# Stick-breaking attention: score units and turned tiles taken from the last key down, divided where the scan is divided

### What does this kernel compute?

```python
def stick_breaking_mixer(q, k, v, pos):
    def block(args):
        qb, qpos = args
        z = jnp.einsum('bqhd,bshd->bhqs', qb, k).astype(jnp.float32) * D_HEAD ** -0.5
        causal = (pos[None, :] < qpos[:, None])[None, None]
        sp = jnp.where(causal, jax.nn.softplus(z), 0.0)
        tail = lax.cumsum(sp, axis=3, reverse=True)
        a = jnp.exp(jnp.where(causal, z - tail, -jnp.inf))
        return jnp.einsum('bhqs,bshd->bqhd', a.astype(v.dtype), v)
```

### What was edited?

For the upper block a step has units of 1024, 520 and 520 keys in place of three of 688; both blocks now take their units from the last key down. The first scan of an upper step waits for its first unit alone, and the second scan for all of them. From step 4 on the groups of four tiles are turned from the last key down, with the 16 meta keys last as before. Tiles over 1040 keys, and all real tiles of the lower block, wait for the first scan alone; the others for the second.

```diff
+def stick_units(g):
+    n = group_keys(g)
+    return [(a, b) for a, b in ((NKEY - HALF, NKEY), (HALF // 2 + N_META // 2, NKEY - HALF), (0, HALF // 2 + N_META // 2)) if b <= n]
+
+def falling_groups(g):
+    return [tiles for tiles in tile_groups(g)[-2::-1]] + [[0]]
...
+    RISING = 4
...
-        units += [(s, c0, c1) for c0, c1 in score_units(g)]
+        units += [(s, c0, c1) for c0, c1 in stick_units(g)]
...
-    tr = Transposes([tile_groups(g) for g, _ in steps])
+    tr = Transposes([falling_groups(g) if s >= RISING else tile_groups(g) for s, (g, _) in enumerate(steps)])
...
+    firsts = [bs[0] for bs in tr.by_step if bs]
...
-            pe.wait_ge(scanned, w + 1)
+            if tiles[0] > HALF // P or steps[w][0] == 0 and tiles != [0]:
+                pe.wait_ge(upper_done, w + 1)
+            else:
+                pe.wait_ge(scanned, w + 1)
...
-                                           turned(b)[:, P * i:P * i + P], start=tiles[0] == 1 and i == 0, stop=k == 0)
+                                           turned(b)[:, P * i:P * i + P], start=b in firsts and i == 0, stop=k == 0)
...
-            dve.wait_ge(act_unit, first_unit[s + 1])
+            dve.wait_ge(act_unit, first_unit[s] + 1 if steps[s][0] == 1 else first_unit[s + 1])
             nc.vector.tensor_tensor_scan(upper[:, ::-1], upper[:, ::-1], hidden[:, ::-1], 1.0,
                                          ALU.mult, ALU.max).then_inc(upper_done, 1)
             dve.wait_ge(upper_done, s + 1)
+            dve.wait_ge(act_unit, first_unit[s + 1])
```

### What does the profiler show before the change?

One profiled execution on the slowest core, in us unless ns is written; L12 is line 12 of the kernel. 1 busy time (PEld: TensorE's weight loads), 2 busy tenths in 40 slices (PEclk: granted clock), 3 DMA queues, 4 the chain that ended last, 5 costly groups with the idle time before them and its releaser, 6 DMA issues. The chain is left out here.

```text
span 725.5 us, 11557 instructions; the slowest of 8 cores (711.7 to 725.5 us)
## 1 busy us (share of the span) xinstructions
PE 631.1 (87%) x4427; PEld 564.1 (78%) x4427; DVE 422.0 (58%) x707; ACT 344.2 (47%) x657; POOL 80.3 (11%) x49
## 2 busy tenths in 40 slices
PE   2968999988859999999999995999578989999695
PEld 1967999987848989996888874778466879887584
DVE  4562565557536554999999734576644535443343
ACT  4442665566545551344441133566445747556141
POOL 0000000000011210112016322020130410000000
PEclk9987999999978999999999997999999999999798
DMA  8999587434140642123137686999400200000351
GB/s 219 257 212 257 178 227 221 129 105 150 45 137 16 145 133 94 54 94 123 65 100 203 183 198 130 225 292 175 119 2 0 89 30 2 1 2 2 91 228 58
DMA packets 92789, 90.50 MB, mean 125 GB/s; under 512 B 8927, under 2 KB 82063, under 8 KB 91326
## 3 DMA queue, kind: packets, MB, share of 16 engines
q1 hardware_dynamic: 92734, 89.76, 44.6%
HBM read 66.18 MB, written 22.50 MB: 122 GB/s over the span
## 5 line engine op out<-in xcount | busy, mean ns | idle before, releaser
L465 PE MATMUL p_ps<-h_hi 128*128 128x256 f32 (+1 forms) x240 | 73.4, 306 | 12.7 <-DVE p_stage L669 6.8
L465 PE MATMUL p_ps<-h_lo,h_hi 128*128 128x256 f32 (+1 forms) x240 | 71.4, 297 | 0.0
L1574 DVE TENSOR_TENSOR_SCAN m_rem<-m_rem,key_raw 128x1024 f32<-128x1024 f32 x16 | 36.6, 2287 | 59.0 <-ACT m_rem L1527 59.0
L465 PE MATMUL p_ps<-h_hi,h_lo 128*128 128x256 f32 (+1 forms) x240 | 70.7, 295 | 0.0
L465 PEld LDWEIGHTS p_ps<-h_hi 128*128 128x128 f32 x240 | 48.4, 202 | 14.1 <-issue 10.7
L974 PE MATMUL b_ps<-h_hi,m_w_hi 128*128 128x416 f32 (+1 forms) x160 | 56.6, 354 | 0.4 <-DVE m_stage L1203 0.4
L1156 DVE TENSOR_SCALAR_CACHE_REDUCE plain_ki<-plain_first_keys,b_mids 128x2064 f16<-128x2064 f32 x24 | 56.5, 2354 | 0.0
L974 PE MATMUL b_ps<-h_lo,m_w_hi 128*128 128x416 f32 (+1 forms) x160 | 56.4, 352 | 0.0
L974 PE MATMUL b_ps<-h_hi,m_w_lo 128*128 128x416 f32 (+1 forms) x160 | 56.3, 352 | 0.0
L974 PE MATMUL b_ps<-m_w_hi,h_hi 128*128 128x512 f32 (+1 forms) x136 | 53.4, 393 | 1.3 <-DVE m_stage L1203 1.3
L974 PE MATMUL b_ps<-m_w_lo,h_hi 128*128 128x512 f32 (+1 forms) x136 | 54.0, 397 | 0.0
(11 more groups left out here) (255 smaller groups left out, 1516.1 us busy)
## 6 DMA issues: line engine op xcount, KB each, us to landing
p_xt<-in_x SPq DMA_DIRECT2D x16, 512.0 KB, 5.7
plain_h_hi<-in_w_own SPq DMA_DIRECT2D x15, 512.0 KB, 5.9
plain_h_lo<-in_w_own SPq DMA_DIRECT2D x15, 512.0 KB, 6.2
s_k_c<-m_stage SPq DMA_DIRECT2D x32, 208.0 KB, 2.4
h_hi<-s_k_c SPq DMA_DIRECT2D x12, 516.0 KB, 18.8
key_raw<-in_w_key SPq DMA_DIRECT2D x8, 512.0 KB, 4.0
s_v_c<-plain_h_lo SPq DMA_DIRECT2D x16, 256.0 KB, 3.1
plain_h_lo<-s_v_c SPq DMA_DIRECT2D x16, 256.0 KB, 3.5
```

The costliest lines, as they stand in the source:

```text
L465: ins = nc.tensor.matmul(out, w, h, start=k == 0 and j == 0, stop=k == KT - 1 and j == 2)
L1574: nc.vector.tensor_tensor_scan(upper[:, ::-1], upper[:, ::-1], hidden[:, ::-1], 1.0, ALU.mult, ALU.max).then_inc(upper_done, 1)
```

### How fast was the old version?

| | us |
|---|---|
| time, median of 3 runs | 723.35 (720.73 to 725.88) |
| time of the profiled execution | 727.35 |
| its span, slowest core (core 2) | 725.5 |
| spans of the other cores | 711.7 to 719.0 |
| PE / DVE / ACT / POOL busy, core 2 | 631.1 / 422.0 / 344.2 / 80.3 |
| the scans of the last 1024 keys (L1574), 16 | 36.6 busy, first at 426.0, last at 531.2 |

### What was expected?

TensorE was taken as busiest, with the gate load and the VectorE chain at the tail as fixed waits setting when parts end: 723.35 - 3.9 + 3.9 - 0 = about 723.3 us; predicted 723.2 us, between 719.5 and 727.0.

### Faster or slower?

The kernel now needs 0.54% more time.

The changed kernel took 728.88 us (median of 13 runs, 726.06 to 730.42), against 724.49 us for the kernel before in the same comparison: ratio 1.0054, 95% interval 1.0032 to 1.0076. It is about 4 us slower. The profiled execution took 729.23 us; its slowest core, core 4, has a span of 727.4 us.

The account below looks back on a forecast made before the run.

Parts of the forecast that it names:

- The change removes TensorE's wait for the second scan: Stick-breaking sweep: TensorE's four waits for the lower scan, 5.6 us in all, are what the change can remove directly.
- the 3.9 us read from the slowest core's waits in the middle: Middle of the sweep, before the gate stall: the part of the 5.6 us by which TensorE would arrive earlier.
- The gate load comes no earlier: Gate load issued at 516.38 us behind other loads: ScalarE's wait takes back the 3.9 us, sweep goes on at same time.
- the 9.7 us forecast: ScalarE's wait for the gate load, 5.82 us before, expected to grow to about 9.7 us.
- At the tail the transposes start up to 1.70 us earlier, the copies do not: Sweep's tail: eight transposes start earlier, but bank copies start at 537.30 us either way behind ScalarE and VectorE; gain 0.
- The moved sigmoids cost nothing: Upper steps on ScalarE: new sigmoids take 2.24 us per step against 2.23 us, so no cost.
- The strongest way to slower: Score banks held longer (2.5 us) and clock falling longer at gate stall (1 to 2 us): 727.5 us; over 1% slower: 0.04.

### Why was the prediction wrong?

The prediction was no change, 723.2 us within 719.5 to 727.0. The kernel took 728.88 us, 0.54% more than before (95% interval 0.32 to 0.76%), which is out of the range.

**The main cause of the loss is TensorE's clock, brought down in the tail of the sweep and again behind it by the last eight transposes of the sweep, which now start earlier.** The measure here is the mean of the eight cores' spans over the timed runs. Putting only those transposes back behind the second scan took it from 719.7 to 717.6 us (-2.2 ± 1.2), where the kernel before has 717.0. Putting only them early into the kernel before took it from 717.0 to 718.9 us (+1.9 ± 1.2). That is about 2 of the 2.8 us, but the size is loose: the second difference is clear of 0 however the runs are counted, the first is not (-1.4 ± 1.8 us with a run more). The profiles show it more sharply. From the last but one transpose of the 16 meta keys to the last instruction, 21 of the 48 profiled cores with these transposes late, between two and four cores of each profile, take 188.4 to 189.2 us, and all 32 with them early take 190.7 us or more. With the change, cores 1, 4 and 6 take 194.8 to 194.9 us: the clock falls to its lower level for 6.8 us in the tail itself, so that the next stage starts 8.9 to 9.0 us behind that transpose and not 7.94, and falls again 17 us behind the next stage's start. The other five take 191.2 to 192.4 us, with a fall behind the sweep alone, as four cores of the kernel before do (191.0 to 192.3). So what the early start takes away is the group of fast cores. The fall 14 to 18 us behind the sweep's end, on 30 of 32 cores against 23 of 48, is the later and weaker mark of it.

Point by point:

- *The change removes TensorE's wait for the second scan, 5.6 us.* Right: the wait is gone from the profile. But ScalarE reached the gate load only 1.7 us earlier on the mean of the cores, not the 3.9 us read from the slowest core's waits in the middle. One part of the difference was measured: the first transposes start 0.6 us later, since the longer first units hold the score banks in steps 0 and 1; with the old units in those steps ScalarE reached the gate load another 1.2 us sooner.
- *The gate load comes no earlier, so what is saved is waited again, and the sweep goes on at the same time.* The mechanism was right: the wait grew from 3.7 to 6.6 us on the mean of the cores. The 9.8 us on the slowest core, next to the 9.7 us forecast, is luck: it is another core than the one the forecast was read from. "At the same time" was not quite: the gate sigmoid started at 97.6 us after the first score against 96.4 us, though at 95.9 and 96.0 us in two other kernels with nearly the same sweep, so that this 1.2 us is not settled as a cost of the change. From the gate sigmoid to the sweep's end every profile with the gate load in its old place and the early waits has 19.0 to 19.1 us, the kernel before 18.1 us. A longer wait in front of that part does cost: with the gate load later, its gate sigmoid 2.8 us later, the kernel before had a mean of the cores 5.3 us higher.
- *At the tail the transposes start up to 1.70 us earlier, the copies do not: gain there 0.* **This is the step that failed.** The copies do start right behind ScalarE's high part of the gated output as before, and where the clock stays up the sweep's tail is as long to 0.01 us (7.94 us). But the step counted only when things start, and took an early start without a taker to be free. The transposes ran 1.4 us earlier and left one idle time of 2.36 us behind them, and on three of eight cores the clock fell right there: their tail took 8.9 to 9.0 us, and they lost about 6.3 us up to the last instruction against cores whose clock stays up. The runs show about 2 us in the mean of the cores where the step had 0.
- *The moved sigmoids cost nothing.* Right for ScalarE's time, 2.24 us against 2.23 us in an upper step. But the new units are not free by themselves: with them alone in the kernel before, the mean of the cores rose by 2.3 ± 1.4 us. ScalarE then reached the gate load 0.7 us later, where with the earlier waits added it came 1.7 us earlier.
- *The strongest way to slower: a score bank held 0.3 us longer in each of eight steps, and the clock falling for longer at the gate stall, 727.5 us.* It named the clock, but at the gate stall only and not as the likeliest case. With the gate load early, so that no stall was left, the changed kernel still took 1.0 us longer behind the sweep, and was level with the kernel before with the same early load (711.8 and 712.2 us, mean of the cores).

The Trainium skill says in TensorE: Matmul & The Clock Gate, section "What's actually happening", that the clock gate is set by how busy TensorE has been recently; the runs agree, and add that the same work and the same idle time (2.7 us) in another order are enough to turn it. In the section "A second HAM failure mode: psum-queue depth-cycling" the page tells of short idle times between groups of matmuls that make the clock swing again and again. The sweep's tail is like it only in that its idle times are short, the longest 2.36 us with the change and 1.70 us with the last transposes late; that bank cycling is what brings the clock down is not shown by any run here.

What stays open: the remaining 0.6 ± 1.2 us between the kernel before and the change with its last tiles late, which is not told from 0; how the 2.3 us of the new units alone and the waits that they make room for add up in the full change; and why the clock falls in the tail on some cores and only behind the sweep on others. No run here looks inside the clock's control.

### What carries over to other kernels?

Before a wait is removed, ask who takes what comes earlier: here the middle savings ended in front of a load that nothing moved, and the last in front of a copy that waited for another engine. An early start without a taker is not free on TensorE, since it changes where the engine is idle, and its clock can fall there and again in a later stage; compare the granted clock behind the change, stretch by stretch and on all cores, before blaming the stage that got slower. And the gate load was the larger prize: issuing it about 13 us earlier took the kernel before from 717.0 to 712.2 us in the mean of the cores, by moving one line.

### What did the runs show of the hardware?

TensorE's clock between its two levels (2.4 and 1.2 GHz) decides differences of this size: a stretch of 3.5 us at 0.51 of the clock behind the sweep did 10 matmuls where a core at full clock got through 21, and with a second, longer fall some 130 us behind the sweep the difference was 2.6 to 3.8 us on the cores of the kernel before, and with a fall of 6.8 us in the tail besides it was about 6.3 us. Whether it falls differs from core to core in one execution of one program (4 of 8 cores before), which is one reason why cores that do the same work have spans of 711.7 to 725.5 us.

The small scan of 128x16 elements takes 0.25 us in most steps and 2.16 us in the last one, where it runs beside GpSimd's gate product. Core 0 of the changed kernel with the last tiles late:

```profile
517.24 3.30 POOL L1455 TENSOR_TENSOR plain_h_hi<-plain_h_hi,plain_first_keys 128x1024 f32<-128x1024 f32 x1 [5.25 <-ACT plain_first_keys L1534]
...
518.42 2.16 DVE L1595 TENSOR_TENSOR_SCAN m_rem<-m_rem,c_zero 128x16 f32<-128x16 f32 x1
```

Both end within 0.04 us of each other (520.54 and 520.58 us). That the one holds the other is read from these times; no run takes them apart.
